# First attention round: order of TensorE's work, wait for constants, and who splits two weight pieces

### What is the reference?

```python
def diff_attention(x, w_in, q_gain, k_gain, lq1, lk1, lq2, lk2, subln, w_out, lambda_init):
    q, k, v = jnp.split(x @ w_in, [2 * H * dh, 4 * H * dh], axis=-1)
    q = rmsnorm(q.reshape(B, T, H, 2, dh), q_gain) * (dh ** -0.5)
    k = rmsnorm(k.reshape(B, T, H, 2, dh), k_gain)
    ...
    for s in range(0, T, QBLOCK):
        sc = jnp.einsum('bqhcd,bkhcd->bhcqk', q[:, s:e], k[:, :e])
        ...
        p = jax.nn.softmax(sc, axis=-1)
        pd = p[:, :, 0] - lam * p[:, :, 1]
        outs.append(jnp.einsum('bhqk,bkhe->bqhe', pd, v[:, :e]))
    ...
```

### What does the change do?

TensorE doesn't wait for the constants ahead of q; it waits ahead of the mean. Its order in round 0 becomes q, k, mean, first half of v, columns, both averages, second half of v, turn of v; rounds 1 to 8 keep their order. ScalarE squares q and k ahead of the rounding of piece 3, and rounds pieces 1 and 2 at other places among the squares of x. VectorE subtracts for pieces 0 and 1, piece 0 behind the second chunk of x and piece 1 behind the last; GpSimd begins with piece 2.

```diff
-    def tensor(self, pe):
+    def tensor(self, pe, consts):
...
+        project(0, 0, x_ready)
+        project(0, 1)
+        pe.wait_ge(consts, 16)
+        self.norms.mean(pe, 0)
+        half = DC // 2
+        ring.multiply(pe, self.job(0, 2), c.bank(6), x, [(j, j) for j in range(half)], True, False)
+        self.norms.columns(pe, 0)
+        help_fm(0, 0)
+        help_fm(0, 1)
+        mm = ring.multiply(pe, self.job(0, 2), c.bank(6), x, [(j, j) for j in range(half, DC)], False, True)
+        ring.done(mm, self.job(0, 2))
+        turn_v(0)
+        for r in range(1, 9):
...
             if go:
                 square(r, 0)
+                if r == 0:
+                    square(0, 1)
                 ring.round(act, self.job(r, 0) + 3)
-                square(r, 1)
+                if r:
+                    square(r, 1)
                 ring.round(act, self.job(r, 1) + 3)
...
             @block.gpsimd
-                for i in range(3):
-                    ring.rest(pool, i)
+                ring.rest(pool, 2)
...
             @block.tensor
-                pe.wait_ge(k_in, 16)
-                diff.tensor(pe)
+                diff.tensor(pe, k_in)
...
             @block.scalar
+                ring.round(act, 1)
                 for m in range(DC):
                     norms.square(act, 0, m, buf["sqt"])
-                    if m in (1, 4):
-                        ring.round(act, 1 + m // 4)
+                    if m == 3:
+                        ring.round(act, 2)
...
             @block.vector
                 for m in range(DC):
                     norms.low(dve, 0, m, g)
+                    if m == 1:
+                        ring.rest(dve, 0)
+                ring.rest(dve, 1)
                 diff.vector_dots(dve)
```

More of the change, by code:

```diff
@@ L266, in round, with rest @@
         self.c.nc.scalar.copy(self.high[s][:, 0:k, :], self.slab[s][:, 0:k, :]).then_inc(self.rounded[s], 1)
-    def rest(self, pool, i):
+    def rest(self, eng, i):
         if i >= len(self.jobs):
@@ L272, in rest @@
         k = self.jobs[i].shape[1]
-        pool.wait_ge(self.rounded[s], n + 1)
-        self.c.nc.gpsimd.tensor_tensor(self.low[s][:, 0:k, :], self.slab[s][:, 0:k, :],
+        eng.wait_ge(self.rounded[s], n + 1)
+        eng.tensor_tensor(self.low[s][:, 0:k, :], self.slab[s][:, 0:k, :],
                                        self.high[s][:, 0:k, :].bitcast(F32), ALU.subtract).then_inc(self.split[s], 1)
@@ L1368, in x_ready @@
             pe.wait_ge(self.norms.xlow, j + 1)
[L1370 to L1375, removed]
+        project(0, 0, x_ready)
[11 more added lines that the diff above has]
+        for r in range(1, 9):
+            go = r < 8
+            pe.wait_ge(self.q_ok, r)
+            pe.wait_ge(self.k_ok, r)
+            scores(ORDER[:4])
             if go:
-                project(r, 0, None if r else x_ready)
+                project(r, 0)
             else:
@@ L1380, in tensor @@
                 fill(0, range(6), True)
[L1381 to L1388, removed]
+            pe.wait_ge(self.shifted, 8 * (r - 1) + 1)
+            scores(ORDER[4:6])
+            pe.wait_ge(self.shifted, 8 * (r - 1) + 2)
+            scores(ORDER[6:])
             if go:
@@ L1393, in tensor @@
                 fill(1, range(6), True)
-            if r == 0:
-                self.norms.columns(pe, 0)
             if r > 1:
                 mean_o(r - 1)
-            if attend:
-                pe.wait_ge(self.normed, 4 * r)
-                turn()
+            pe.wait_ge(self.normed, 4 * r)
+            turn()
             if go:
-                if r:
-                    help_fm(r, 1)
-                emit_wait(pe, self.v_ok, r)
+                help_fm(r, 1)
+                pe.wait_ge(self.v_ok, r)
                 project(r, 2)
-                if not r:
-                    help_fm(r, 1)
             else:
                 pe.wait_ge(self.v_ok, 8)
-            if attend:
-                emit_wait(pe, self.o_log, r - 1)
-                values(r)
+            emit_wait(pe, self.o_log, r - 1)
+            values(r)
             if go:
```

### Where does the old version spend its time?

How to read it: one execution, slowest core, us unless ns; L and a number is a source line. 1 busy time by engine, 2 the same in 40 slices (tenths; PEclk the granted TensorE clock), 3 DMA queues, 4 the chain that set the end, 5 groups by cost and what they waited for, 6 DMA issues and landing times.

```text
span 1878.0 us, 23904 instructions
## 1 busy us (share of the span) xinstructions
PE 1799.1 (96%) x8412; PEld 1431.5 (76%) x8412; DVE 1031.5 (55%) x1893; ACT 913.2 (49%) x1558; POOL 641.8 (34%) x359
## 2 busy tenths in 40 slices
PE   5999998999999999999999999999998999999997
PEld 4777766788887776677888888887776788888885
DVE  4455535899998488843555554123335555555212
ACT  5555553788887334344544444222446544444321
POOL 3222233121121132332444444444442344444442
PEclk9999998999999999989999999999999999999998
DMA  7332323899998222221333323333332223323331
GB/s 277 133 128 67 137 67 125 328 385 385 388 378 308 71 84 67 80 79 57 95 97 101 98 93 96 97 99 107 124 106 63 68 91 100 100 91 98 93 104 65
DMA packets 70407, 259.55 MB, mean 138 GB/s; under 512 B 13595, under 2 KB 16795, under 8 KB 57896
## 3 DMA queue, kind: packets, MB, share of 16 engines
q1 hardware_dynamic: 65672, 250.97, 39.2%
q0 software_dynamic: 4640, 7.32, 1.0%
HBM read 247.52 MB, written 18.43 MB: 142 GB/s over the span
## 4 chain that ended last, share of the span: by engine, by line
PE 57%; DVE 3%; ACT 2%; issue 2%; POOL 1%; SPq 0%; DMA 0%; DVEq 0%; POOLq 0%; ACTq 0%
PE ps L207 17%; PE ps L209 17%; PE ps L208 17%; ACT prob L654 2%; PE ps L530 1%; PE ps L543 1%; PE ps L553 1%; DVE selb L1170 1%; DVE m L1169 1%; DVE prob L726 1%; POOL ring_wl L274 0%; DVE prob L711 0%; PE ps L576 0%; PE ps L1045 0%; DVE fo L2642 0%
## 5 line engine op out<-in xcount | busy, mean ns | idle before, releaser
L274 POOL TENSOR_TENSOR ring_wl<-ring_w,ring_wh 128x1024 fp32r<-128x1024 f32 (+1 forms) x229 | 544.6, 2380 | 929.2 <-ACT ring_wh L266 929.1
L207 PE MATMUL ps<-two_x_high,ring_wh 128*128 128x512 f32 x1064 | 421.2, 396 | 0.0
L209 PE MATMUL ps<-two_x_high,ring_wl 128*128 128x512 f32 x1064 | 415.2, 390 | 0.0
L208 PE MATMUL ps<-two_x_low,ring_wh 128*128 128x512 f32 x1064 | 415.1, 390 | 0.0
L266 ACT CAST ring_wh<-ring_w 128x1024 fp32r<-128x1024 f32 (+1 forms) x229 | 235.3, 1030 | 205.3 <-PE ps L209 204.6
L207 PEld LDWEIGHTS ps<-two_x_high,ring_wh 128*128 128x128 f32 x1064 | 200.2, 188 | 49.0 <-issue 7.1
L209 PEld LDWEIGHTS ps<-two_x_high,ring_wl 128*128 128x128 f32 x1064 | 200.3, 188 | 42.4
L208 PEld LDWEIGHTS ps<-two_x_low,ring_wh 128*128 128x128 f32 x1064 | 200.4, 188 | 41.7 <-issue 1.2
L926 ACT ACTIVATE acc<-ps,param 128x512 f32<-128x512 f32 x88 | 68.6, 779 | 172.0 <-DVE ps L946 172.0
L207 PE MATMUL ps<-hid_high,ring_wh 128*128 128x512 f32 x352 | 136.9, 389 | 0.0
L208 PE MATMUL ps<-hid_low,ring_wh 128*128 128x512 f32 x352 | 136.9, 389 | 0.0
(11 more groups left out here) (322 smaller groups left out, 3184.4 us busy)
## 6 DMA issues: line engine op xcount, KB each, us to landing
ring_w<-in_w_ff_up SPq DMA_DIRECT2D x88, 512.0 KB, 3.7
one_wg<-in_w_gate SPq DMA_DIRECT2D x32, 1024.0 KB, 8.1
one_wu<-in_w_up SPq DMA_DIRECT2D x32, 1024.0 KB, 8.3
one_wd<-in_w_down SPq DMA_DIRECT2D x32, 1024.0 KB, 8.8
ring_w<-in_w_ff_down SPq DMA_DIRECT2D x32, 448.0 KB, 3.3
ring_w<-in_w_da SPq DMA_DIRECT2D x24, 512.0 KB, 3.7
ring_w<-in_w_ff_down SPq DMA_DIRECT2D x16, 512.0 KB, 3.5
ring_w<-in_w_rel SPq DMA_DIRECT2D x12, 512.0 KB, 3.8
```

Of the source, the lines that this page charges most:

```text
L207: mm(out, wh, xh, start=start, stop=False)
L208: mm(out, wh, xl, start=False, stop=False)
L209: return mm(out, wl, xh, start=False, stop=stop)
L274: self.c.nc.gpsimd.tensor_tensor(self.low[s][:, 0:k, :], self.slab[s][:, 0:k, :], self.high[s][:, 0:k, :].bitcast(F32), ALU.subtract).then ...
```

### How fast was the old version?

| what | value |
|---|---|
| median of 3 runs | 1878.74 us (1878.02 to 1882.58) |
| the profiled execution: time, span | 1879.88 us, 1878.0 us |
| TensorE (PE) busy, of the span | 1799.1 us, 96% |
| VectorE (DVE), ScalarE (ACT), GpSimd (POOL) busy | 55%, 49%, 34% |
| share of the chain that ended last: PE, DVE, ACT | 57%, 3%, 2% |

### Faster or slower?

The edit hardly moved the run time (-0.37%).

The changed kernel takes 1872.41 us (median of 6 runs, 1870.8 to 1873.87), beside 1878.64 us for the kernel before (6 runs). The ratio is 0.9963, with a 95% interval of 0.9953 to 0.9972: 6.2 us faster, with an interval of about 5.3 to 8.8 us. The two profiled executions differ by more, 9.0 us.

The account below looks back on a forecast made before the run. TensorE was taken to bound the first attention round: mean at 24.1 us, its work to 32.8, v's copy and turn 1.7, scores near 34.5, 8.3 us earlier; nearly all reaches the end: 1871.0 us, range 1868.5 to 1875.5.

Parts of the forecast that it names:

- the main mechanism: First attention round: TensorE bounds it; q needs no constant, idle gaps shrink, and round 1's scores start 8.3 us earlier.
- the stretch behind the mean: Round 0 on TensorE, from the mean at 24.1 us to the next round's scores near 34.5 us.
- The start of q and the mean: Round 0: q starts near 9.9 us instead of 16.27, the mean at 24.1 where it was at 24.97.
- The split that VectorE was forecast to do: Ahead of q: VectorE subtracts the first weight piece in about 1.22 us, after ScalarE rounds it until 8.55 us.
- the mean can't move much: Round 0: the mean follows ScalarE's and VectorE's squares and adds, now behind two subtractions; 24.1 us instead of 24.97.
- The 7.5 us given for q: Start of round 0: q takes as long as before because its slow first matmuls stay, ending near 17.4 us.
- Mean, first half of v and columns: TensorE work from the mean's start, nearly without idle time: 1.1, 2.8 and 1.0 us.
- The two averages: TensorE's averages in round 0, between columns and the rest of v: 1.0 us together.
- the second half of v: TensorE's rest of v in round 0, behind the averages: 2.8 us, ending at 32.8 us.
- copy and turn of v take about 1.7 more, while q and k are finished in parallel: End of round 0, behind v: 1.7 us after 32.8, so the scores begin near 34.5 us.
- the lead at the scores: Start of round 1's scores: near 34.5 us instead of 42.85, which is 8.3 us earlier.
- the feared absorption in the expert stage: Expert stage: shifted loads make the 8 us be waited out again and more, 1881 us; slower given 0.04.

### Why was the prediction right, and where a term was off?

The measured 1872.41 us is near the 1871.0 that were forecast, and the main mechanism was as forecast, but the stretch behind the mean was sized too short.

- **The main cause.** TensorE's first round is held by the sum of squares that the mean needs. ScalarE and VectorE have it complete only at about 23.7 to 25.7 us in every profile, however early q starts. Without the wait for the constants TensorE has room for q and k ahead of that point, and k's 5.5 us fill what would otherwise be idle time. With only the mean put back ahead of k, TensorE idled 6.12 us, the next round's scores started at 42.86 us (42.85 before the change, 35.43 with it), and the time was 1879.75 us beside 1879.52 for the kernel before: the gain was gone. The 7.4 us at the scores are 5.5 for k's place (17.88 us from mean to scores before, 12.40 in the changed kernel with k's average put back behind v), 0.8 for the place of that average (12.40 to 11.62), and 1.2 for an earlier mean, 0.3 of it only because the first weights came earlier in that execution.
- **The halves don't add up.** With only the wait removed from the kernel before, q started 4.4 us earlier but the mean no earlier (25.82 us, with first weights 0.8 us later than in the profile before); the time was 1881.69 us beside 1879.84. With the changed kernel's order and the wait put back, the mean started at 29.21 us, behind q and k, and the scores 2.1 us earlier than before (1877.73 us).
- **The start of q and the mean.** They were forecast at 9.9 and 24.1 us and came at 9.54 and 23.81. The split that VectorE was forecast to do in 1.22 us took 1.23. That the mean can't move much was right, and it is the step on which the forecast hung; but its 24.1 us was put without a sum, so the nearness of that number is in part luck. With GpSimd's splits put back the mean started 1.53 us later than with VectorE's, 0.40 of it for later weights. The 7.5 us given for q (16.27 to 23.9) are 7.6.
- **The term that was off.** From mean to scores the prediction summed 10.4 us; it took 11.62. Mean, first half of v and columns took 4.8 us, near the forecast 4.9. The two averages took 1.4 us (28.57 to 29.99) and not 1.0, the second half of v 3.2 (to about 33.2) and not 2.8, and the step "copy and turn of v take about 1.7 more, while q and k are finished in parallel" came to about 2.2. The finish of q, 0.75 us in the kernel before, took 2.62 beside GpSimd's next splits, so k was finished only at 35.3 us and TensorE waited 0.78 us for it. So the lead at the scores is 7.4 us and not 8.3. First the kernel before, then the changed one:

```profile
41.29 0.75 DVE L1560 SCALAR_TENSOR_TENSOR one_qT<-one_raw,one_qgain,one_tmp 128x512 f32<-128x512 f32 x1 [7.67 <-ACT one_tmp L1480]
```

```profile
29.35 4.72 POOL L274 TENSOR_TENSOR ring_wl<-ring_w,ring_wh 128x1024 fp32r<-128x1024 f32 x2 [8.63 <-ACT ring_wh L266]
32.01 2.62 DVE L1564 SCALAR_TENSOR_TENSOR one_qT<-one_raw,one_qgain,one_tmp 128x512 f32<-128x512 f32 x1 [3.16 <-ACT one_tmp L1484]
34.55 0.74 DVE L1564 SCALAR_TENSOR_TENSOR one_kT<-one_raw,param,one_tmp 128x512 f32<-128x512 f32 x1
```

GpSimd splits until 34.07 us, and VectorE's operation, begun at 32.01, ends half a microsecond later; the same operation right behind it takes 0.74. The Trainium skill, in SBUF — State Buffer, section "SBUF: two separate sides", says that a VectorE operation with two SBUF inputs and a GpSimd operation that reads SBUF need the same pair of ports, that whichever starts first holds it for its whole instruction, and that the other is blocked. The trace agrees: 2.62 us when begun during a split, 0.74 when not.

- **k's average amid v** is worth 0.8 us from mean to scores: put back behind v, it brought back a wait of 2.3 us for v's copy, but took away two of 0.7 and 0.8.
- **The lead reaches the end.** All later stages shift along; the feared absorption in the expert stage, where the DMA engines are full at 386 GB/s, didn't come. The gain of 6.2 us is a little less than the whole lead, as forecast (7.7 of 8.3). The lead of 7.4 us at the scores is within the interval of the measured gain, about 5.3 to 8.8 us around 6.2.

### What carries over to other kernels?

A wait at the start of the busiest engine is worth only what the next wait behind it leaves: find when that one's data comes, and count the work that can be put ahead of it. Here dropping the wait gave nothing, moving independent work ahead of the next one gave 2.1 us at the next round's scores, and both gave 7.4. Size finishing steps on VectorE beside GpSimd's work by a row taken beside such work, not by a lone one.

### What did the runs show of the hardware?

An idle stretch can cost more than its length. With only the wait removed, TensorE idled 6.31 us ahead of the mean, and the windows view (clock third from the right) shows 0.50 behind it, the 1.2 GHz level, before it is back at 2.4 GHz:

```profile
15.90:19.40 3.50, 3.50 (x16) 2.66 (x14) 3.40 (x6) 1.17 (x2) 2.94 (x1) 1.00 0.76 302
...
25.90:29.30 3.40, 3.40 (x6) 2.08 (x7) 0.04 (x1) 1.32 (x2) 0.00 (x0) 0.50 1.00 369
29.40:35.00 5.60, 5.60 (x23) 4.07 (x21) 1.31 (x2) 1.57 (x2) 2.40 (x1) 0.98 1.03 420
```

That is where the 1.87 us between mean and scores went: from the start of the mean to that of k's last matmul it took 8.1 us (25.82 to 33.90) where the kernel before took 6.2 (24.97 to 31.19), and the rest took the same. The Trainium skill, in TensorE: Matmul & The Clock Gate, section "What's actually happening", says that the slow level is the default and that activity releases it. The rows agree: 0.50 in the stretch behind the idle time, 0.98 in the next, with matmuls in both. The first matmuls of q, the kernel's first, step by 0.43 us in every profile as well, in the changed kernel from 9.54 to 13.55 us, although its clock reads 1.00 there; so the step is the surer sign.

Less expected: shortly after attention TensorE waits 2.32 to 2.35 us for a weight split in every kernel. In four of the seven profiles the clock fell within 1.5 us behind that wait, in three it didn't, the kernel before and the changed one among them. With the wait for the constants put back into the changed kernel it fell (0.52 from 249.5 to 253 us):

```profile
248.71 0.47 PE L207 MATMUL ps<-one_o_high,ring_wh 128*128 128x512 f32 x1 [2.33 <-POOL ring_wl L274]
...
250.36 0.63 PE L209 MATMUL ps<-one_o_high,ring_wl 128*128 128x512 f32 x1
250.79 0.63 PE L207 MATMUL ps<-one_o_high,ring_wh 128*128 128x512 f32 x1
```

In the changed kernel the same wait left it alone (a step of 0.23 us):

```profile
243.40 0.47 PE L207 MATMUL ps<-one_o_high,ring_wh 128*128 128x512 f32 x1 [2.33 <-POOL ring_wl L274]
...
245.10 0.40 PE L208 MATMUL ps<-one_o_low,ring_wh 128*128 128x512 f32 x1
245.33 0.39 PE L209 MATMUL ps<-one_o_high,ring_wl 128*128 128x512 f32 x1
```

From the last attention matmul to the first routing of tokens the four took 65.6 to 65.7 us, the other three 64.0 to 64.1. A change of 6 us is thus measured over a spread of 1.6 us that goes with a single wait elsewhere, and so is every time of the experiments; the start of round 1's scores lies ahead of it. How often the clock falls there in the kernel before and in the changed one can't be told, as only one execution of each was profiled.
